# A decoder trunk's expert phase: the first pair's turned rows are made by products with 0/1 matrices

**Profile.** How to read it: one execution, slowest core, us unless ns; L and a number is a source line. 1 busy time by engine, 2 the same in 40 slices (tenths; PEclk the granted TensorE clock), 3 DMA queues, 4 the chain that set the end, 5 groups by cost and what they waited for, 6 DMA issues and landing times.

```text
span 1504.4 us, 23232 instructions
## 1 busy us (share of the span) xinstructions
PE 1263.0 (84%) x8184; PEld 1113.6 (74%) x8184; DVE 1004.0 (67%) x1284; ACT 805.6 (54%) x875; POOL 172.9 (11%) x176
## 2 busy tenths in 40 slices
PE   6999999887199999999169999998853999999960
PEld 6999898787187777777169998988852877777750
DVE  3598534256288888887755984342662888888958
ACT  3544424133078888886326444241323888888851
POOL 5012322000600000000200122210002000000011
PEclk8999989798599999999579999997976999999985
DMA  9535321141679999997502223211416999999933
GB/s 267 194 113 154 102 88 57 60 168 42 216 285 389 388 386 399 387 387 295 183 24 63 74 83 101 88 57 60 168 56 229 375 391 388 392 389 388 400 125 137
DMA packets 124525, 321.52 MB, mean 214 GB/s; under 512 B 12058, under 2 KB 57824, under 8 KB 124320
## 3 DMA queue, kind: packets, MB, share of 16 engines
q1 hardware_dynamic: 102288, 248.02, 44.9%
q10 hardware_dynamic: 11728, 42.11, 7.6%
q0 software_dynamic: 10432, 30.36, 6.0%
HBM read 278.17 MB, written 42.31 MB: 213 GB/s over the span
## 4 chain that ended last, share of the span: by engine, by line
PE 51%; DVE 17%; issue 13%; ACT 9%; DVEq 4%; DMA 3%; ACTq 2%; POOL 1%; POOLq 0%; SPq 0%
PE ps L631 15%; PE ps L1058 9%; PE ps L897 7%; DVE ws L1960 5%; PE ps L1035 5%; PE ps L639 4%; ACT ws L1375 3%; DVE ws_more L1960 2%; PE ps L682 2%; DVEq L2086 1%; PE ps L1017 1%; PE ps L820 1%; DMA xd<-x,di 1%; POOL xd L563 1%; ACT L1446 1%
## 5 line engine op out<-in xcount | busy, mean ns | idle before, releaser
L631 PE MATMUL ps<-xsT,ws 128*128 128x260 f32 x2112 | 272.9, 293 | 7.6 <-DVE ws L1556 4.0
L631 PEld LDWEIGHTS ps<-xsT,ws 128*128 128x128 f32 x2112 | 268.3, 198 | 12.9 <-issue 7.3
L1035 PE MATMUL ps<-ws,XeT 128*128 128x512 f32 x1152 | 276.6, 396 | 0.7 <-DVE XeT L2096 0.7
L1035 PEld LDWEIGHTS ps<-ws,XeT 128*128 128x128 f32 x1152 | 215.7, 190 | 46.7 <-issue 1.1
L1960 DVE TENSOR_TENSOR ws<-raw,ws 128x1024 fp32r<-128x1024 f32 x128 | 152.4, 1221 | 14.6 <-ACT ws L1375 13.4
L1577 DVE TENSOR_TENSOR ws<-raw,ws 128x1024 fp32r<-128x1024 f32 x64 | 89.2, 1431 | 87.9 <-ACT ws L1121 86.4
L897 PE MATMUL ps<-ws,xsT 128*128 128x256 f32 (+1 forms) x960 | 128.6, 299 | 16.2 <-DVE xsT L1888 10.8
L1375 ACT ACTIVATE ws<-raw 128x1024 fp32r<-128x1024 f32 x128 | 129.7, 1056 | 22.2 <-PE ps L1058 15.6
L897 PEld LDWEIGHTS ps<-ws,xsT 128*128 128x128 f32 (+1 forms) x960 | 119.8, 186 | 23.4 <-issue 12.5
L1960 DVE TENSOR_TENSOR ws<-raw_a,ws 128x1024 fp32r<-128x1024 f32 x96 | 112.0, 1220 | 3.2 <-ACT ws L1375 3.1
L1375 ACT ACTIVATE ws<-raw_a 128x1024 fp32r<-128x1024 f32 x96 | 98.7, 1058 | 13.1 <-PE ps L1035 13.1
(11 more groups left out here) (365 smaller groups left out, 1818.5 us busy)
## 6 DMA issues: line engine op xcount, KB each, us to landing
raw<-in_exp_w_up SPq DMA_DIRECT2D x96, 512.0 KB, 8.4
raw<-in_exp_w_gate SPq DMA_DIRECT2D x64, 512.0 KB, 8.3
raw<-in_w_in SPq DMA_DIRECT2D x56, 512.0 KB, 5.7
raw_b<-in_exp_w_gate SPq DMA_DIRECT2D x48, 512.0 KB, 8.6
raw_a<-in_exp_w_down SPq DMA_DIRECT2D x48, 512.0 KB, 5.1
raw_b<-in_exp_w_down SPq DMA_DIRECT2D x48, 512.0 KB, 7.9
raw_a<-in_exp_w_up SPq DMA_DIRECT2D x32, 512.0 KB, 8.4
raw<-in_exp_w_down SPq DMA_DIRECT2D x32, 512.0 KB, 8.4
```

What stands on the lines that cost most here:

```text
L631: op = nc.tensor.matmul(ps[:, b + 2 * c + th, 0:HALF], w[a][:, k, c * P:(c + 1) * P], xsT[:, bb, 4 * half + k, th * HALF:(th + 1) * HALF], ...
L1035: op = nc.tensor.matmul(ps[:, 2 * e + m, :], XeT[:, bb, e, 2 * q + kk, :], w[a][:, kk, :], start=q + kk + i3 == 0, stop=q == 3 and kk == 1 ...
```

**Starting point.**

- median of 3 runs: 1503.4 us (1503.24 to 1504.12)
- the profiled execution's own time: 1506.27 us
- its span: 1504.4 us
- granted TensorE clock, mean: 0.904
- TensorE busy: 1263.0 us (84%)
- TensorE weight load busy: 1113.6 us (74%)
- VectorE busy: 1004.0 us (67%)
- ScalarE busy: 805.6 us (54%)
- GpSimd busy: 172.9 us (11%)
- moved by DMA: 321.52 MB, mean 214 GB/s

**Computes.**

```python
def _moe(x, router_w, router_b, wg, wu, wd):
    Bn, T, D = x.shape
    xt = x.reshape(Bn * T, D)
    logits = (xt @ router_w + router_b).astype(jnp.float32)
    probs = jax.nn.softmax(logits, axis=-1)
    pg = probs.reshape(-1, N_GROUPS, EXP_PER_GROUP)
    group_score = lax.top_k(pg, TOP_K)[0].sum(-1)
    g_sel = jnp.argmax(group_score, axis=-1)
    in_group = jnp.take_along_axis(pg, g_sel[:, None, None], axis=1)[:, 0]
    vals, idx = lax.top_k(in_group, TOP_K)
    gates = vals / vals.sum(-1, keepdims=True)
    expert_idx = g_sel[:, None] * EXP_PER_GROUP + idx
    combine = jnp.sum(jax.nn.one_hot(expert_idx, N_EXPERTS, dtype=jnp.float32) * gates[..., None], axis=1)
    h = jax.nn.silu(jnp.einsum('nd,edf->nef', xt, wg)) * jnp.einsum('nd,edf->nef', xt, wu)
    y = jnp.einsum('nef,efd->nd', h * combine[:, :, None].astype(h.dtype), wd)
    return y.reshape(Bn, T, D).astype(x.dtype)

for l in range(DEPTH):                     # DEPTH = 2
    ...                                    # three mixers give y_mix
    x = _layernorm(ALPHA * x + y_mix, ln1_g[l], ln1_b[l])
    x = _layernorm(ALPHA * x + _moe(x, ...), ln2_g[l], ln2_b[l])
```

**Patch.** VectorE compares each token's position in experts 0 and 1 of the layer with a row of slot numbers and writes a 0/1 matrix `chosen` for each, in the space of `Xe`. For tokens not in the expert the position is made negative. TensorE multiplies x by it, in 8 column groups times 5 token tiles for each expert, which leaves the first pair's turned rows in `ps`. The loads of these two experts' rows from HBM and their turning are gone in the first pass; all rows are still stored, and the wait for the stores is ahead of the loads of the next pair. A second pass, if there is one, loads its first pair as before. Some semaphores are merged.

```diff
+    t["slot"] = np.broadcast_to(np.arange(SLOTS), (P, SLOTS))
...
+        first_at = sb("first_at", [P, TILES, 2])
...
+        chosen = Xe.rearrange("p e (t c) -> p e t c", c=SLOTS)[:, :, 0:TILES, :]
...
@@ tensor
-                op.then_inc(s["pos_ps"], 1)
+                op.then_inc(s["routing_ps"], 1)
...
-                pe.wait_ge(s["routed"], l + 1)
+                def first_pair():
+
+                    for e in range(2):
+                        wait_apart(pe, s["first_chosen"], l * 2 + e + 1)
+                        for k in range(KC):
+                            for t in range(TILES):
+                                r = rows_of(t)
+                                rows = x[0:r, t, :].rearrange("s (p k) -> s k p", k=KC)
+                                op = nc.tensor.matmul(ps[:, 2 * e + k // 4, (k % 4) * P:(k % 4) * P + SLOTS], rows[:, k, :],
+                                                      chosen[0:r, e, t, :], start=t == 0, stop=t == TILES - 1,
+                                                      skip_group_check=True)
+                        op.then_inc(s["xt_ps"], 1)
+                        pe.sem_inc(xe_loaded[e], 16)
+
                 for i in range(4):
                     pe.wait_ge(pair_free[i], (l + 1) * PAIR_TURNS[i] + 1)
+                first_pair()
+                pe.wait_ge(s["routed"], l + 1)
                 most = pe.value_load(cnt_i[0:1, l:l + 1], min_val=0, max_val=TOK)
...
-                        n0 = pe.snap((before + rnd) * PAIRS)
-                        for e in range(2):
-                            turn_x(n0, e)
                         with pe.Fori(0, PAIRS - 1) as g:
                             experts(g, False)
                         experts(PAIRS - 1, True)
+                        with pe.If(most > rnd * SLOTS + SLOTS):
+                            for e in range(2):
+                                turn_x(pe.snap((before + rnd + 1) * PAIRS), e)
@@ scalar
                             if not last:
                                 nxt, g1 = act.snap(n + 1), act.snap(g + 1)
+                                wait_apart(act, s["rows_out"], (l + 1) * (TILES * 32))
                                 for e in range(2):
                                     load_rows(g1, e)
...
                         n0 = act.snap((before + rnd) * PAIRS)
-                        act.wait_ge(s["rows_out"], (l + 1) * (TILES * 32))
-                        for e in range(2):
-                            load_rows(0, e)
                         turned_x(n0, 0)
...
+                            for e in range(2):
+                                act.dma_start(Xe[:, e, :], xd_v[e, r1]).then_inc(xe_loaded[e], 16)
@@ vector
                 V.tensor_copy(posm[0:DEC_BATCH, 4, :], ps[0:DEC_BATCH, b, 64:80])
+                V.tensor_reduce(cnt[:, 0:1], ps[:, b, 80:96], AX.X, ALU.max)
+                TS(first_at[:], rt[:, 5, :, 0:2], float(PASSES * SLOTS), -float(PASSES * SLOTS), ALU.mult, ALU.add)
+                dve.drain()
+                free(dve, 0, 1)
+                TT(first_at[:], first_at[:], posm[:, :, 0:2], ALU.add)
+                dve.drain()
+
+                def choose():
+
+                    for e in range(2):
+                        TT(chosen[:, e], table("slot").unsqueeze(1).to_broadcast([P, TILES, SLOTS]),
+                           first_at[:, :, e:e + 1].to_broadcast([P, TILES, SLOTS]), ALU.is_equal).then_inc(s["first_chosen"], 1)
+                choose()
                 V.memset(keep_x[:], float(ALPHA))
```

More of the change, by code:

```diff
@@ L56 @@
               ("qdec", C_HEADS * P), ("kdec", C_HEADS), ("mean128", P), ("mean64", P), ("blockdiag", P),
-              ("before", P), ("ebase", N_EXPERTS), ("key4", 4), ("key16", 16), ("seqdelta", DEC_BATCH)]
+              ("before", P), ("ebase", N_EXPERTS), ("key4", 4), ("key16", 16), ("seqdelta", DEC_BATCH), ("slot", SLOTS)]
 TABLE_AT, _n = {}, 0
@@ L286, in build_program @@
         ps = ctx.enter_context(nc.psum_tensor("ps", [P, 8, 512], f32))
-        SEMS = """waits_apart conv_loaded ident_loaded tables_loaded params_loaded zeroed params_ready small_in small_exp prob_exp lg_shifted x_tile_ready
+        SEMS = """waits_apart conv_loaded ident_loaded tables_loaded params_loaded zeroed params_ready exp_in exp_done x_tile_ready
           passes_known m_high m_low m_used w_high v_split e_used
@@ L293, in build_program @@
           k_sig q_silu v_b g_b k_ready clamped log_ab arg_ready e_ready qk_ready lev_ps lev_done
-          eb_ready p_ready tr_ps kT_sb ks_sb vx_ready kv_ps s_new ds_ps s_ready o_ps sq_sb ms_ps ms_root y_b y_a
+          eb_ready p_ready tr_ps kT_sb vx_ready kv_ps s_new ds_ps s_ready o_ps sq_sb ms_ps ms_root y_b y_a
           hg_out hg_in
-          rot_swapped rot_sin rot_k rot_q v_c g_c sc_ps sc_ready qd_ready cks_ps ctr_ps ckT_sb cks_sb cvx_ready ckv_ps cs_new
+          rot_swapped rot_sin rot_k rot_q v_c g_c sc_ps sc_ready cks_ps ctr_ps ckT_sb cks_sb cvx_ready ckv_ps cs_new
           cds_ps cs_ready co_ps co_sb cmean_ps cd_ready csq_sb cvar_ps cvar_root y_c cs_out cs_in
           y_high y_low mv_ready std_ready  ln_loaded w_out_ps ln1_done x1T_ps x1T_sb
-          lg_ps mask_ready pos_ps routed first_high first_low
-          blanked rows_out xt_ps xe_high xe_low silu_done h_done ht_ps ht_high ht_low
+          routing_ps mask_ready routed first_high first_low
+          blanked rows_out first_chosen xt_ps xe_high xe_low silu_done h_done ht_ps ht_high ht_low
           ye_sb out_rows got_scaled combined out_done
@@ L731, in _ @@
                 b = take(2, 1)
-                pe.wait_ge(s["ks_sb"], l + 1)
+                pe.wait_ge(s["kT_sb"], l + 1)
                 pe.wait_ge(s["vx_ready"], (l + 1) * 4)
@@ L827, in retained @@
                     pe.wait_ge(s["sc_ready"], l * 2 + j + 1)
-                    pe.wait_ge(s["qd_ready"], l * 2 + j + 1)
                     pe.wait_ge(s["cs_ready"], l * 2 + j + 1)
@@ L988, in _ @@
                 turn_x1(4, take(3, 1))
-                logits(4).then_inc(s["lg_ps"], 1)
+                logits(4).then_inc(s["routing_ps"], 1)
                 b = take(0, 1)
@@ L1150, in _ @@
                 free(act, 0, 2)
-                act.wait_ge(s["small_in"], l + 1)
+                act.wait_ge(s["exp_in"], 2 * l + 1)
                 nc.scalar.activation(lamt[:, 0, :], lamt[:, 0, :], ACT.Exp)
@@ L1154, in _ @@
                 act.drain()
-                act.sem_inc(s["small_exp"], 1)
+                act.sem_inc(s["exp_done"], 1)
                 mixer_highs(3)
@@ L1269, in _ @@
                 act.drain()
-                act.sem_inc(s["ks_sb"], 1)
                 act.sem_inc(s["kT_sb"], 1)
@@ L1409, in _ @@
                 high(pair0, 2)
-                act.wait_ge(s["lg_shifted"], l + 1)
-                nc.scalar.activation(rt[:, 0], rt[:, 0], ACT.Exp).then_inc(s["prob_exp"], 1)
+                act.wait_ge(s["exp_in"], 2 * l + 2)
+                nc.scalar.activation(rt[:, 0], rt[:, 0], ACT.Exp).then_inc(s["exp_done"], 1)
                 highs(pair0, 3, 6)
@@ L1500, in _ @@
                             act.wait_ge(s["combined"], again + 1)
+                            r1 = nc.s_assert_within(act.snap(rnd + 1), 1, PASSES - 1,
+                                                    skip_runtime_bounds_check_because="the last pass has no other behind it")
+                            for e in range(2):
+                                act.dma_start(Xe[:, e, :], xd_v[e, r1]).then_inc(xe_loaded[e], 16)
                             highs(act.snap(again * PAIRS), 0, 6)
@@ L1605, in _ @@
                 dve.drain()
-                dve.sem_inc(s["small_in"], 1)
-                dve.wait_ge(s["small_exp"], l + 1)
+                dve.sem_inc(s["exp_in"], 1)
+                dve.wait_ge(s["exp_done"], 2 * l + 1)
                 TS(lamt[:, 1, :], lamt[:, 0, :], 2.0, None, ALU.add)
@@ L1813, in scores_done @@
                     dve.sem_inc(s["sc_ready"], 1)
-                    dve.sem_inc(s["qd_ready"], 1)
                 def states_done(j, first):
@@ L1964, in _ @@
                 lows(pair0, 0, 2)
-                dve.wait_ge(s["lg_ps"], l + 1)
+                dve.wait_ge(s["routing_ps"], 2 * l + 1)
                 TT(lg[:, 0:4, :], ps[:, 4, 0:64].rearrange("p (t e) -> p t e", t=4),
@@ L1983, in _ @@
                 dve.drain()
-                dve.sem_inc(s["lg_shifted"], 1)
+                dve.sem_inc(s["exp_in"], 1)
                 lows(pair0, 2, 3)
-                dve.wait_ge(s["prob_exp"], l + 1)
+                dve.wait_ge(s["exp_done"], 2 * l + 2)
                 V.tensor_reduce(sm, rt[:, 0], AX.X, ALU.add)
@@ L2047, in _ @@
                 b = 0
-                dve.wait_ge(s["pos_ps"], l + 1)
+                dve.wait_ge(s["routing_ps"], 2 * l + 2)
                 V.tensor_copy(posm[:, 0:4, :], ps[:, b, 0:64].rearrange("p (t e) -> p t e", t=4))
                 V.tensor_copy(posm[0:DEC_BATCH, 4, :], ps[0:DEC_BATCH, b, 64:80])
```

(4 more changed lines are left out.)

**Forecast.** TensorE, with DMA beside it, was taken to bound the expert stretch, and a latency chain the stretch ahead. Gaining 14.5 us per layer, 2 less in the second, 28 us in all, gave 1475 us, range 1465 to 1484.

**After the run.** The kernel now needs 2.8% more time.

The changed kernel took 1544.99 us (median of 4 runs, 1543.68 to 1547.19) against 1503.32 us: the ratio is 1.0275 with a 95% interval of 1.0257 to 1.0292. It is 41.7 us slower, where 28 us less were forecast.

What follows compares the result with a forecast made beforehand.

Steps and rivals of the forecast that it cites:

- the path would be VectorE's selection and TensorE's products alone: From reading positions to the experts' start: no wait for HBM stores and loads, experts starting 17.5 us earlier, near 396.5 us.
- the first selection: VectorE's first 128x640 selection after the positions: some 0.8 us, scaled from 1.2 us for 128x1024, ready near 382.8 us.
- The cost of the products: TensorE's 80 products before the experts: 0.11 us each at full clock, 0.25 at half, about 12 us in all.
- the clock would come back 5.7 us after the start: During TensorE's 80 products: some 23 run slow, 57 fast; the warm clock gives the experts about 2 us more.
- not all of an earlier start arrives: At the experts' start: row stores overlap the first weight reloads, so 14.5 us per layer arrives of TensorE's 19.5.
- the busy DMA queues can win only their idle time: Around the experts' start, saturated queues can win DMA idle time between 406 and 420 us, near 11 us, as a floor.
- The way to a slower end: Products at half clock take 20 us; late stores and row loads delay ScalarE's splitting over 12 us: about 1510 us, slower 0.03.
- 14.5 us for one layer and 2 less for the other: Gain from the experts' earlier start, less in the second layer because its stores end sooner: 28 us in total.
- the idle time of the DMA engines: DMA share 0.45 between 406 and 417 us, next to nothing until 420: near 11 us idle.

**Why the prediction was wrong.**

The main cause of the slowdown: the products that make the first pair's turned rows held TensorE for 47.7 us a layer, on the path, where the prediction gave them 12 us and the way through HBM had left room for about 33. From the positions to the experts' first product it was 50.7 us in both layers, against 34.4 and 32.6 before. That is 34.5 of the 37.9 us by which the spans differ. Three things make up the 47.7 us: each product is two records of TensorE's trace and not one; every record reads a strided stationary tile; and the 8-row tile stands in every fifth product.

Point by point:

- That the path would be VectorE's selection and TensorE's products alone was right. The stores and loads left the chain, and the first selection cost 0.84 us against 0.8 forecast.
- The cost of the products, 80 at 0.11 us each at full clock and 12 us in all, is the step that failed first. The prediction read 0.11 us a product from lines of earlier f32 products, but 0.11 us is the time of a record, and each f32 product of this kernel has two records: 80 products are 160 records (320 in two layers, where the turning it replaced has one record for each column group). At the forecast rates, 5.7 us of cold records at 0.25 us and the rest at 0.11 us, 160 records would have been about 21 us. With neighbouring elements in the stationary tile and the loops over tiles and column groups exchanged they were 21.0 us, and the kernel took 1489.2 us. So with all else as forecast the record count alone was enough to leave the range, which ended at 1484.
- That the clock would come back 5.7 us after the start, so that some 23 products are slow and the rest fast, also failed. The clock stayed at 0.50 for all 47.7 us with TensorE busy by the profile in every one. What held it down was the order of the work: the products went through the five token tiles for each column group, the last of them 8 rows high. With the two loops exchanged, same products, the clock came back 4.6 us after the start; with the first tile alone it came back after 5.6 us. Arriving warm didn't help: behind 46 wide products the first 3.4 us (6.4 in layer 2) had full clock, and then it fell. A dense matrix in place of the 0/1 one changed nothing (47.67 us).
- Each 8-row tile also cost time of its own. The four steps around it took 0.374, 0.399, 0.368 and 0.398 us instead of 0.240, some 0.58 us more in all, 9 us for the 16 of a layer. Exchanging the loops gave 8.5 us back, and the kernel took 1526.5 us.
- The stride was not in the prediction at all. A product reads every eighth element of a row of x as its stationary tile. Such a record takes 0.24 us at half clock and at full clock; with neighbouring elements it takes 0.21 and 0.11 us. The Trainium skill, "SBUF — State Buffer", section "Door 1: The DMA port swizzle", says that SBUF lines have 16 bytes and that each access which crosses to a new line costs extra, so 4 fp32 elements are the widest free stride. By that rule a stride of 8 fp32 costs, and these products agree. The turning of before reads its stationary tile with the same stride and followed at 0.21 us at half clock and 0.11 at full, so there the measurement decides: the stride was free.
- The two causes depend on each other. The products of a layer took 43.7 us with neighbouring elements alone, 39.2 with the loops exchanged alone and 21.0 with both: 4.0, 8.5 and 26.6 us less. The kernel took 1532.6, 1526.5 and 1489.2 us. The stride keeps the record at 0.24 us, so a full clock buys nothing; in the first order the clock stays down, so the shorter record is worth only 0.027 us.
- That not all of an earlier start arrives was right, but the reason given, that the busy DMA queues can win only their idle time, isn't what the trace shows. With the products of the first tile alone the experts started 42.5 us earlier over two layers than before, and the kernel gained 23 us. The expert stages grew by 5.1 and 8.1 us because ScalarE's program waits for all row stores before it loads the next pair's rows and splits on: it split nothing for 6.3 us in layer 1 and 9.9 in layer 2, the last store having landed 10.96 and 13.18 us after its issue where it had taken 8.60 and 7.54 before. The DMA share was about 1.0 all the while, so the busy queues may be why the stores landed late; no run shows it. With neighbouring elements and the loops exchanged the experts start later, the stores have landed by then, and the stages grew by only 0.4 and 1.3 us.
- The way to a slower end that the prediction named had two parts. The products at half clock throughout did come about. They were priced at 20 us, with half of the record count and without the 8-row tile's cost: 80 at 0.25 us where there were 160 at 0.298. The late stores holding up ScalarE's splitting did not come about in the changed kernel, where the products end after the stores, but did with the first tile alone.
- Two sums of the prediction are off by little. 14.5 us for one layer and 2 less for the other make 27 us, not 28. And the idle time of the DMA engines from its rows, a share of 0.45 over 11 us and about nothing over 3 more, is 9 us rather than 11.

What stays open: which property of the mixed sequence keeps the clock down. In the changed kernel the loads of the stationary tiles stop for 0.22 us on both sides of each 8-row tile. But with the loops exchanged the clock also fell in each run of 8-row products, and in the first of them the loads had no gap: so the 8-row products themselves are a rival to the changes of height, and no run decides between them. Exchanging the loops also changes the order of the sums in PSUM; the two weren't separated, nor was an 8-row tile padded to 128 rows.

**What to carry to other kernels.**

Count TensorE's work in the records that the trace has for that kind of product, not in calls of the code: an f32 product here was two, an f32r product of parts or a turning one. Take the time of a record from a row with the same layout of the stationary operand, and ask whether that time follows the clock at all. Keep tiles of different heights in separate runs of products, not in turn. Before moving work ahead of a store, look at which engine's program waits for that store, and what stands behind the wait.

**What the runs showed of the hardware.**

- The strided stationary tile of an f32 product sets a time that doesn't follow the clock: 0.240 us a record at 0.50 and 0.238 at 1.00, against 0.213 and 0.112 us with neighbouring elements. Turning with the same stride doesn't show it (0.213 and 0.110).
- A change from 128-row to 8-row tiles or back made two steps longer, by 0.13 and 0.16 us with the strided tile; the weight loads show a gap of 0.22 us there. The Trainium skill, "TensorE: Matmul & The Clock Gate", section "Step-by-step: what each phase is for", says that weight loads are pulled ahead of products in flight if their row groups don't conflict or if they go to the background buffer. The gaps would fit a load that isn't pulled ahead, but no run here shows it, nor which of the two conditions would fail.
- TensorE can be busy by the profile for 47.7 us without a gap and keep a granted clock of 0.50, and it can lose a full clock while busy: behind 46 wide products after 3.4 and 6.4 us, and with the loops exchanged in each run of 16 records of 8-row tiles at 0.24 us.
